# U's first quarter in a PEER layer: 20 of 32 half blocks computed as split products

### What is the reference?

```python
def peer_block(h, w_q, sub_keys, u_tab, v_tab):
    T = h.shape[0]
    q = (h @ w_q).reshape(T, PEER_HEADS, 2, D_HALF)
    s = jnp.einsum('thpe,pke->thpk', q, sub_keys).astype(jnp.float32)
    s1, i1 = lax.top_k(s[:, :, 0], PEER_TOPK)
    s2, i2 = lax.top_k(s[:, :, 1], PEER_TOPK)
    cand = (s1[..., :, None] + s2[..., None, :]).reshape(T, PEER_HEADS, PEER_TOPK * PEER_TOPK)
    top_s, top_c = lax.top_k(cand, PEER_TOPK)
    e1 = jnp.take_along_axis(i1, top_c // PEER_TOPK, axis=-1)
    e2 = jnp.take_along_axis(i2, top_c % PEER_TOPK, axis=-1)
    expert = e1 * N_KEYS + e2
    g = jax.nn.softmax(top_s, axis=-1)
    a = jnp.einsum('td,thkd->thk', h, u_tab[expert]).astype(jnp.float32)
    coef = (g * jax.nn.gelu(a)).astype(h.dtype)
    return jnp.einsum('thk,thkd->td', coef, v_tab[expert])
```

### What does the change do?

In the first quarter 20 of the 32 half blocks of each layer (numbers 0 to 2, 6 to 13, 18 to 24, 30 and 31) become split products; 12 stay fp32. ScalarE makes their upper parts, GpSimd their low parts, and GpSimd's gathers come after the last of them. The parts of h (`h_hi`, `h_lo`) are now made chunk by chunk during the query projection, before the quarter begins. To make room, qT and the two tiles of scores (S2) move to another buffer. The later 224 half blocks are as before.

```diff
@@ -107,7 +107,10 @@
 HBLK = BLK // 2
 HI_SLOTS = 4
 HI_LEAD, LO_LEAD = 3, 2
-SPLIT = 7 * EQ
+FIRST_SPLIT = [0, 1, 2] + list(range(6, 14)) + list(range(18, 25)) + [30, 31]
+NFIRST = len(FIRST_SPLIT)
+LATER = 7 * EQ
+SPLIT = NFIRST + LATER
 
 NROW = SH * TOP
 STAGE_BUFS = 2
@@ -287,9 +290,9 @@
         masks = view(big, 4736, NSAMP)
         iota = view(big, 15872, P)
 
-        qT = view(wide, 0, HP, T)
-        S2 = view(mid, 0, 2, HP * NK)
-        Ssam = view(mid, 2 * HP * NK, 2 * SH, NK)
+        qT = view(big, 0, HP, T)
+        S2 = [view(big, at, HP * NK) for at in (EQ * TD, 2 * EQ * TD - HP * NK)]
+        Ssam = view(big, EQ * TD + HP * NK, 2 * SH, NK)
         cand = view(big, EQ * T + 2048, PH, NCAND)
 
         eq = big[:, EQ * T + 4096:EQ * T + 5120].bitcast(F16)
...
@@ -563,8 +567,18 @@
                     pool.wait_ge(rows_added, layer * NROW + k - ADD_BUFS + 1)
                 pool.dma_start(add_bufs[k % ADD_BUFS], staged_rows[layer, k]).then_inc(rows_back[k % ADD_BUFS], 16)
 
+            def first_low(layer, k):
+
+                half = FIRST_SPLIT[k]
+                pool.wait_ge(hi_made, layer * SPLIT + k + 1)
+                pool.tensor_tensor(w_lo[:, half % (2 * R), :],
+                                   ring[:, half // 2 % R, half % 2 * HBLK:(half % 2 + 1) * HBLK],
+                                   w_hi[:, k % HI_SLOTS, :], ALU.subtract).then_inc(first_lo_made, 1)
+
             def peer_moves(layer):
 
+                for k in range(NFIRST):
+                    first_low(layer, k)
                 pool.wait_ge(rows_known, layer + 1)
                 gather(layer, 0, NROW * DC)
                 stage_row(layer, NROW - 1)
@@ -847,25 +861,6 @@
                                               hot2[:, j % RH, c, t // 2, :, t % 2], start=(c == 0), stop=(c == GATE_PARTS - 1))
                         g.then_inc(gate_full, 1)
 
-                def up_whole(q):
-
-                    n0 = state["block"]
-                    k0 = A0[f"U{layer}"] + q * EQ
-                    pe.wait_ge(act_free, A0[f"U{layer}"])
-                    for j in range(EQ):
-                        r = arrived(n0 + j // 2)
-                        if j == EQ - SLOTS_EARLY:
-                            slot_transposes()
-                        pe.wait_ge(act_free, k0 + j - 3)
-                        for c in range(DC):
-                            at = ((j % 2) * DC + c) * P
-                            last = pe.matmul(ps[:, j % 4, 0:T], ring[:, r, at:at + P], hT[:, c, :],
-                                             start=(c == 0), stop=(c == DC - 1))
-                            if c == 0 and j % 2 == 0:
-                                last.then_inc(blocks_begun, 1)
-                        last.then_inc(act_full, 1)
-                    state["block"] += EQ // 2
-
                 def product(out, h, tile, hi, lo, start, stop):
 
                     at = slice(tile * P, (tile + 1) * P)
@@ -877,20 +872,59 @@
                         two.then_inc(halves_begun, 1)
                     return pe.matmul(out, w_lo[:, h % (2 * R), at], hi, start=False, stop=stop)
 
+                def up_first():
+
+                    n0 = state["block"]
+                    k0 = A0[f"U{layer}"]
+                    for h in range(EQ):
+                        if h == EQ - SLOTS_EARLY:
+                            slot_transposes()
+                        out = ps[:, (h + 1) % 4, 0:T]
+                        split = h in FIRST_SPLIT
+                        if split:
+                            k = FIRST_SPLIT.index(h)
+                            pe.wait_ge(first_lo_made, layer * NFIRST + k + 1)
+                        else:
+                            r = arrived(n0 + h // 2)
+                        pe.wait_ge(act_free, k0 + h - 3)
+                        for c in range(DC):
+                            if h == 0:
+                                pe.wait_ge(h_lo_made, layer * DC + c + 1)
+                            if split:
+                                at = slice(c * P, (c + 1) * P)
+                                one = pe.matmul(out, w_hi[:, k % HI_SLOTS, at], h_hi[:, c, :], start=(c == 0), stop=False)
+                                two = pe.matmul(out, w_hi[:, k % HI_SLOTS, at], h_lo[:, c, :], start=False, stop=False)
+                                last = pe.matmul(out, w_lo[:, h % (2 * R), at], h_hi[:, c, :],
+                                                 start=False, stop=(c == DC - 1))
+                                if c == 0:
+                                    two.then_inc(halves_begun, 1)
+                            else:
+                                at = (h % 2 * DC + c) * P
+                                one = last = pe.matmul(out, ring[:, r, at:at + P], hT[:, c, :],
+                                                       start=(c == 0), stop=(c == DC - 1))
+                            if c == 0 and h % 2 == 0:
+                                one.then_inc(blocks_begun, 1)
+                        last.then_inc(act_full, 1)
+                    state["block"] += EQ // 2
+
...
@@ -932,10 +966,8 @@
                     state["half"] += EQ
                     state["block"] += EQ // 2
 
-                pe.wait_ge(h_ready, (1 + 2 * layer) * DC + DC)
-                up_whole(0)
+                up_first()
                 pe.wait_ge(dve_free, D0[f"V{layer}"])
-                pe.wait_ge(h_lo_made, layer + 1)
                 up(1, FIRST)
                 down(0)
                 up(2, LAST_UP)
...
@@ -1284,14 +1316,21 @@
                     if DC - HI_LEAD <= c:
                         early_upper(e0, c - (DC - HI_LEAD))
                 norm_part(2 + 2 * layer, e0)
+                def upper_h(c):
+                    act.wait_ge(h_ready, (1 + 2 * layer) * DC + c + 1)
+                    act.activation(h_hi[:, c, :], hT[:, c, :], ACT.Copy).then_inc(h_hi_made, 1)
+
                 for k in range(HI_LEAD + 1, 16):
                     early_upper(e0, k)
+                    if k >= 16 - DC + 1:
+                        upper_h(k - (16 - DC + 1))
+                upper_h(DC - 1)
 
                 block0 = first_split_block[layer]
 
                 def upper_part(k, it=None, per=16):
 
-                    n = layer * SPLIT + k
+                    n = layer * SPLIT + NFIRST + k
                     bl = block0 + k // 2
                     want = 16 * (bl // R + 1)
                     act.wait_ge(landed[bl % R], want if it is None else it * (2 * per) + want)
...
@@ -1442,27 +1481,40 @@
 
                 if layer == 0:
                     act.wait_ge(av_saved, 16 * 2)
+                def upper_first(k):
+
+                    n = layer * SPLIT + k
+                    half = FIRST_SPLIT[k]
+                    bl = block0 + (half - EQ) // 2
+                    act.wait_ge(landed[bl % R], 16 * (bl // R + 1))
+                    if n >= HI_SLOTS:
+                        act.wait_ge(halves_begun, n - HI_SLOTS + 2)
+                    act.activation(w_hi[:, k % HI_SLOTS, :], ring[:, bl % R, (half % 2) * HBLK:(half % 2 + 1) * HBLK],
+                                   ACT.Copy).then_inc(hi_made, 1)
+
+                for h in range(HI_LEAD):
+                    if h in FIRST_SPLIT:
+                        upper_first(FIRST_SPLIT.index(h))
                 b = full(f"s{layer}", 0)
                 act.activation(Ssam.rearrange("p a b -> p (a b)"), ps[:, b, :], ACT.Copy).then_inc(act_free, 1)
                 for m in range(2):
                     for g4 in range(4):
                         b = full(f"s{layer}", 1 + 4 * m + g4)
-                        act.activation(S2[:, m, g4 * 512:(g4 + 1) * 512], ps[:, b, :], ACT.Copy).then_inc(act_free, 1)
-                act.wait_ge(h_ready, (1 + 2 * layer) * DC + DC)
-                act.activation(h_hi[:], hT[:], ACT.Copy).then_inc(h_hi_made, 1)
+                        act.activation(S2[m][:, g4 * 512:(g4 + 1) * 512], ps[:, b, :], ACT.Copy).then_inc(act_free, 1)
                 k0 = A0[f"U{layer}"]
                 for j in range(EQ):
                     if j == EQ - SLOTS_EARLY - 2:
                         act.wait_ge(exp_in, layer + 1)
                         act.activation(gs, gs, ACT.Exp).then_inc(exp_out, 1)
-                    if j >= EQ - SLOTS_EARLY - 1 and j - (EQ - SLOTS_EARLY - 1) < HI_LEAD:
-
-                        upper_part(j - (EQ - SLOTS_EARLY - 1))
+                    if j + HI_LEAD in FIRST_SPLIT:
+                        upper_first(FIRST_SPLIT.index(j + HI_LEAD))
+                    if j + HI_LEAD >= EQ:
+                        upper_part(j - EQ + HI_LEAD)
                     act.wait_ge(act_full, k0 + j + 1)
-                    act.activation(C[:, 0, j, :], ps[:, j % 4, 0:TD], ACT.Gelu_apprx_tanh)
+                    act.activation(C[:, 0, j, :], ps[:, (j + 1) % 4, 0:TD], ACT.Gelu_apprx_tanh)
                     if j == 0:
                         acts_free(0)
```

(37 more changed lines are left out.)

### Where does the old version spend its time?

How to read it: one execution, slowest core, us unless ns; L and a number is a source line. 1 busy time by engine, 2 the same in 40 slices (tenths; PEclk the granted TensorE clock), 3 DMA queues, 4 the chain that set the end, 5 groups by cost and what they waited for, 6 DMA issues and landing times.

```text
span 2206.6 us, 42240 instructions
## 1 busy us (share of the span) xinstructions
PE 2157.0 (98%) x16989; PEld 2019.3 (92%) x16989; DVE 1450.4 (66%) x2914; ACT 907.3 (41%) x1520; POOL 814.5 (37%) x796
## 2 busy tenths in 40 slices
PE   8989999999999999999999999999999999999996
PEld 5889977999999999999987688789999999999996
DVE  6565696896586665468732267949857765635885
ACT  5534311454364435434323242125534543543432
POOL 1000067787776000170242003778767820004310
PEclk9999999999999999999999999999999999999998
DMA  6424366778878775587985144677798777557882
GB/s 224 161 96 169 123 208 218 247 241 307 297 266 280 244 282 171 192 296 281 345 262 171 57 151 141 216 238 234 260 326 272 276 269 277 201 171 241 328 315 92
DMA packets 113268, 504.40 MB, mean 229 GB/s; under 512 B 21537, under 2 KB 21537, under 8 KB 73665
## 3 DMA queue, kind: packets, MB, share of 16 engines
q1 hardware_dynamic: 59760, 350.54, 45.9%
q0 software_dynamic: 42992, 122.49, 16.6%
q10 hardware_dynamic: 10368, 29.36, 3.8%
HBM read 435.14 MB, written 67.17 MB: 228 GB/s over the span
## 4 chain that ended last, share of the span: by engine, by line
PE 87%; POOL 4%; DVE 3%; ACT 2%; DMA 2%; issue 2%; SPq 0%; ACTq 0%; DVEq 0%
PE ps L872 18%; PE ps L873 18%; PE ps L878 18%; PE ps L862 11%; POOL coef L556 4%; PE ps L846 3%; PE ps L1101 1%; PE ps L712 1%; PE ps L714 1%; PE ps L713 1%; PE ps L1023 1%; PE ps L999 1%; DMA sample_acts<-big 1%; PE ps L757 1%; PE ps L809 1%
## 5 line engine op out<-in xcount | busy, mean ns | idle before, releaser
L1886 DVE TENSOR_TENSOR w_lo<-ring,w_hi 128x1024 fp32r<-128x1024 f32 x448 | 545.0, 1221 | 253.2 <-ACT w_hi L1301 237.0
L1301 ACT ACTIVATE w_hi<-ring 128x1024 fp32r<-128x1024 f32 x448 | 474.5, 1060 | 422.0 <-PE ps L873 388.3
L873 PE MATMUL ps<-C_lo,w_hi 128*128 128x256 f32 x2048 | 584.1, 285 | 0.0
L872 PE MATMUL ps<-C_hi,w_hi 128*128 128x256 f32 x2048 | 573.3, 280 | 6.0 <-DVE w_lo L1886 4.1
L878 PE MATMUL ps<-C_hi,w_lo 128*128 128x256 f32 x2048 | 573.1, 280 | 0.0
L872 PE MATMUL ps<-h_hi,w_hi 128*128 128x288 f32 x1536 | 463.1, 302 | 0.0
L873 PE MATMUL ps<-h_lo,w_hi 128*128 128x288 f32 x1536 | 453.0, 295 | 0.0
L878 PE MATMUL ps<-h_hi,w_lo 128*128 128x288 f32 x1536 | 451.6, 294 | 0.0
L546 POOL DMA_INDIRECT acc<-in_V,row_of x256 | 294.6, 1151 | 398.4 <-DVE row_of L1855 297.5
L872 PEld LDWEIGHTS ps<-C_hi,w_hi 128*128 128x128 f32 x2048 | 385.8, 188 | 7.2 <-DVE w_lo L1886 4.5
L873 PEld LDWEIGHTS ps<-C_lo,w_hi 128*128 128x128 f32 x2048 | 385.8, 188 | 0.0
(11 more groups left out here) (296 smaller groups left out, 2892.0 us busy)
## 6 DMA issues: line engine op xcount, KB each, us to landing
ring<-in_U SPq DMA_DIRECT2D x128, 1024.0 KB
ring<-in_V SPq DMA_DIRECT2D x128, 1024.0 KB
mid<-kept_gates SPq DMA_DIRECT2D x96, 256.0 KB, 5.6
ring<-in_peer_q SPq DMA_DIRECT2D x16, 1024.0 KB
staged_rows<-acc POOLq DMA_DIRECT2D x32, 512.0 KB, 5.2
staged_rows<-big POOLq DMA_DIRECT2D x32, 512.0 KB
kept_gates<-mid ACTq DMA_DIRECT2D x32, 512.0 KB
big<-staged_rows POOLq DMA_DIRECT2D x22, 512.0 KB, 7.0
```

What stands on the lines that cost most here:

```text
L872: one = pe.matmul(out, w_hi[:, h % HI_SLOTS, at], hi, start=start, stop=False)
L873: two = pe.matmul(out, w_hi[:, h % HI_SLOTS, at], lo, start=False, stop=False)
L1301: act.activation(w_hi[:, k % HI_SLOTS, :], ring[:, bl % R, (k % 2) * HBLK:(k % 2 + 1) * HBLK], ACT.Copy).then_inc(hi_made, 1)
L1886: dve.tensor_tensor(w_lo[:, n % (2 * R), :], ring[:, n // 2 % R, n % 2 * HBLK:(n % 2 + 1) * HBLK], w_hi[:, n % HI_SLOTS, :], ALU.subtract) ...
```

### How long did it take before?

| | |
|---|---|
| median of 3 runs | 2214.13 us |
| the profiled execution | 2208.45 us |
| its span in the trace | 2206.6 us |
| TensorE busy | 2157.0 us (98%) |
| VectorE busy | 1450.4 us (66%) |
| ScalarE busy | 907.3 us (41%) |
| GpSimd busy | 814.5 us (37%) |
| U's first quarter, fp32 matmuls, both layers | 249.1 us busy |
| VectorE's subtractions for `w_lo`, 1.221 us each | 545.0 us busy |
| ScalarE's `w_hi`, 1.060 us each | 474.5 us busy |
| VectorE's `h_lo` subtraction, one of 2.548 us a layer | 5.1 us busy |
| GpSimd's memset of 128x3264 | 2.8 us |
| GpSimd idle before the coefficient gathers (64 in both layers), until the save of the activations ended | 330.0 us |

### What did the forecast say?

TensorE was taken to bound the changed stage: 28.4 us saved over both layers gave a floor of about 2185.7 us, and some 3 us for the stage's start and late blocks led to 2188 us, range 2180 to 2205.

### What happened to the run time?

Change in run time: -1.3%.

The changed kernel took 2181.64 us, the median of 4 runs (2179.92 to 2183.05), against 2212.49 us for the kernel before (4 runs, 2210.82 to 2215.38). The ratio is 0.9865, 95% interval 0.9852 to 0.9879, so 30.9 us are saved, between 26.8 and 32.7. The forecast was 2188 us, made from a time before of 2214.13 us. The profiled executions are 26.5 us apart by their spans (2206.6 and 2180.1 us).

The account below looks back on a forecast made before the run.

Parts of the forecast that it names:

- The saving per half block: U's first quarter on TensorE: a split half block takes 3.18 us instead of 3.89, saving 0.71 each, 28.4 in both layers.
- GpSimd's pace: GpSimd's low-part subtraction in U's first quarter: estimated 2 to 2.6 us, under the 3.18 us TensorE needs per half block.
- The gathers: GpSimd's gathers of rows begin some 90 us later but still end in time, since GpSimd waits 165 us a layer.
- VectorE's slowing: VectorE's routing in the first quarter: may slow by some 8 us of 91 before TensorE waits; a few expected.
- The 3 us for the start and late blocks: First-quarter stage: 3 us lost in all at the stage's start and for late blocks.
- The strongest way to the other side: GpSimd and VectorE hinder each other: routing loses over 25 us a layer, TensorE waits, 2225 us; chance of slower 0.08.

### Why was the prediction right, and 6 us too cautious?

The main cause of the 30.9 us is TensorE's own work. The stage runs at TensorE's pace before and after the change, and a half block of fp32 products takes 3.88 us in it, a split one 3.20. The time from the score products to U's second quarter fell from 135.21 to 120.90 us in each of the two layers, 28.6 us together, and no other stretch of the trace gained. 26.7 of them come with the split half blocks, 1.9 with the rearrangement. With 8 instead of 20 half blocks split the kernel took 2199.9 us, with none of them 2207.3 us, on a chip where the kernel before took 2211.65; in their traces that stretch takes 128.81 and 134.25 us a layer. So each split half block is worth 0.67 to 0.68 us.

- **The saving per half block.** Forecast 0.71 us each, 28.4 us in all, worked out from matmul counts in a stage that was split already. The stages shrank by 28.6 us, but that match is partly luck: with none split they were already 1.9 us shorter, so the 40 split half blocks brought 26.7 us, 0.67 each. The mechanism was right and the size 1.7 us too large.
- **GpSimd's pace.** Estimated at 2 to 2.6 us from a memset of 3264 elements (2.8 us), with two inputs. It took 2.42 us, under the 3.2 us of a split half block, and TensorE never waited for a low part from GpSimd. By the Trainium skill, page "GPSIMD Engine Reference", section 3.1, an addition of 2048 fp32 takes 4497 ns on GpSimd; half of that, 2.25 us, is an estimate close to the 2.42 us measured for 1024.
- **The gathers.** They were said to end in time although they start some 90 us later. They did: GpSimd's wait for the saved activations shrank from 330.0 to 142.6 us in both layers and did not vanish.
- **VectorE's slowing.** The forecast allowed "some 8 us" before TensorE would wait, and expected "a few". It was more, and the limit was a little further off. From the scores to the routing's last operation 104.0 us passed before, of which 2.55 us were the subtraction for `h_lo` that the change took out, and 109.3 us after: 7.8 us more, and 2.2 us more in the weights behind it, so 10 us. The limit lay near 10 us as well, for two reasons: TensorE came to the transposes at 376.5 us and not at 375.4 (0.7 us of that is a miscount, since 18 split and 12 fp32 half blocks stand ahead of them, not 19 and 11), and the exponential and the weights behind the routing would have cost 2.2 us and not 3.5. The slots were ready at 376.4 us, and TensorE's weight load for the transposes stood idle 0.3 us a layer until then. So the change had no margin left, and that the slowing stayed nearly free of cost is luck.
- **The 3 us for the start and late blocks.** This is the step that failed, in where it put the loss: no such wait came in the stage. The start even gained: the gap of 0.7 us ahead of U's first matmul went. It is gone with none split too. The first products now use another PSUM bank than the one that ScalarE copies last: they began at 272.24 us, while that copy ended at 273.12. What was lost elsewhere in the traces is 2.1 us: 1.0 ahead of the first scores, 0.1 between the two stages and 1.0 behind the second.
- **What was not foreseen.** The rearrangement alone, with no half block split, made the kernel 4.4 us faster (2207.3 against 2211.65 us, interval 2.4 to 7.3). 1.9 us of that stand in the two stages, 1.5 of them the gaps at their start. Where the rest lies is open. A candidate, argued and not shown, is a wait late in layer 1, where the share of the transfer engines is 1.0 (413 GB/s): it took 1.5 us in the trace of before, 2.3 with the change, 3.2 and 7.8 in two other kernels. Only the first left the granted clock at 1.00; the other three were followed by some 3 to 5 us at about 0.5. The one trace of before comes from an execution of 2208.45 us, where the median is 2212.49, and of the 14 other runs of that kernel the five shortest had a mean granted clock of 0.993 or 0.994, the two longest 0.992 and 0.991. That fits such a wait, and it would also be why the medians are 30.9 us apart and the traces 26.5.
- **The distance of 6.4 us.** 1.6 us of it are the reference: the forecast started from 2214.13 us, and the median became 2212.49. By the traces alone the forecast was nearly met: it had 26.1 us saved, and they are 26.5 us apart. The other 4.4 us, by which the medians lie further apart than the traces, are the open part.
- **The strongest way to the other side.** GpSimd and VectorE do exclude each other, as feared. An fp16 multiplication on VectorE took 1.23 us with GpSimd idle and 3.25 us where a subtraction had begun just ahead of it. Two runs show what it can cost. With 20 half blocks again, but chosen so that the subtractions fall on VectorE's operations on two inputs, TensorE waited 8.9 us a layer for the slots and the kernel took 2205.3 us; with all 32 split it waited 40.8 us a layer and the kernel took 2249.0 us, slower than before the change. The change escapes that because most of its subtractions (29 of 48 us a layer; with the other list 19) run beside MAX8, FIND_INDEX8 and MATCH_REPLACE8, which keep their time (one line of FIND_INDEX8 27.8 us in total before, 27.9 us after).

The Trainium skill, page "SBUF — State Buffer", section "SBUF: two separate sides", calls the pair of ports that VectorE and GpSimd share an exclusive lock, taken by VectorE for operations in a 2-port mode or, against a GpSimd operation that reads SBUF, with two SBUF inputs; whichever starts first has it for the whole instruction and "the other fully blocks". The traces agree: the blocked operations ended about one own duration after GpSimd's subtraction had ended, and MAX8 and its kin, which read one fp32 input, were not blocked.

### What carries over to other kernels?

Where TensorE paces a stage, take the worth of a cheaper product from matmul counts in a stage that uses it already; here that gave 28.4 us where the split products brought 26.7. Before work is given to GpSimd, list what VectorE runs beside it by kind: MAX8 and its kin kept their time here, but each operation on two inputs can wait out a whole GpSimd instruction, so placement can be worth as much as the change itself. Then compare the moment at which VectorE's result is needed with the moment it is ready, because the gain ends there: 12 more half blocks turned 31 us saved into 37 us lost.

### What did the runs show of the hardware that was not expected?

- The exclusion is not a slowdown in proportion but a queue. In the kernel with all half blocks split, GpSimd was idle 0.5 to 0.8 us between subtractions of 2.4 to 2.7 us, and VectorE got one operation into each gap: 3.30 us for operations that take 1.22 us alone. 12 more subtractions of 2.4 us on GpSimd (29 us) moved the slots by 33 us.
- One input does not make an operation safe: a TENSOR_SCALAR on 128x128 uint32 took 2.42 us in the kernel with all half blocks split, and 0.22 us in the changed kernel.
- Waiting costs TensorE more than the wait. After 8.9 us of idleness the granted clock was 0.53 from 385 to 390 us, near the lower level of 1.2 GHz, and 1.00 (2.4 GHz) after that; after 40.8 us, 0.50 from 409 to 413 us, 0.97 from 413 to 418 and 1.00 from 418. The six transposes took 421 ns each in place of 272. The two waits of 8.9 us (17.7 us in all) made the stages 22.3 us longer. A wait of 1.5 us left the clock at 1.00, one of 2.3 us was followed by 3.5 us at 0.52.
